# Prompt attention: the scores of both key heads issued side by side, maxima taken in pairs, four probability buffers

## The edit

TensorE issues the scores of a pair of units (both key heads) together, first both products, each with 64 rows of the array, then both masks; the pair waits for both exponentials of the pair before. VectorE weights both units of the last pair and then takes both maxima of the new one. A fourth probability buffer lies in a free part of another tile, and the exponential waits for the transposes of the unit four before.

```diff
-        pbuf = WOF[:, 0:3 * TP].rearrange("p (a n) -> p a n", a=3)
+        pbufs = [WOF[:, u * TP:(u + 1) * TP] for u in range(3)] + [H[:, 5 * PJW + 512:5 * PJW + 512 + TP]]
...
-                def scores(u):
-                    t, g, br, kv = unit(u)
+                def pair_scores(w):
+                    t, g, br, _ = unit(2 * w)
                     n = (t + 1) * P
-                    if u >= 2:
-                        pe.wait_ge(p_ready, at(l, 64, u - 1))
-                    r = slice(kv * HD, kv * HD + HD)
-                    mm(PS[:, u % 2, 0:n], qT[r, g, t * P:(t + 1) * P], kT[r, br, 0:n], True, False)
-
-                    mm(PS[:, u % 2, n - P:n], TRI[:, 1, :], TRI[:, 0, :], False, True).then_inc(sc_ready, 1)
+                    if w >= 1:
+                        pe.wait_ge(p_ready, at(l, 64, 2 * w))
+                    for kv in range(2):
+                        r = slice(kv * HD, kv * HD + HD)
+                        mm(PS[:, kv, 0:n], qT[r, g, t * P:(t + 1) * P], kT[r, br, 0:n], True, False)
+                    for kv in range(2):
+                        mm(PS[:, kv, n - P:n], TRI[:, 1, :], TRI[:, 0, :], False, True).then_inc(sc_ready, 1)
...
                 for u in range(64 + 3):
-                    if u < 64:
-                        scores(u)
+                    if u < 64 and u % 2 == 0:
+                        pair_scores(u // 2)
                     if 2 <= u < 66:
                         turn(u - 2)
...
-                        if u >= 3:
-                            act.wait_ge(pt_ready, at(l, 64, u - 2))
-                        af(pbuf[:, u % 3, 0:n], PS[:, u % 2, 0:n], ACT.Exp, bias=nmx[:, u:u + 1],
+                        if u >= 4:
+                            act.wait_ge(pt_ready, at(l, 64, u - 3))
+                        af(pbufs[u % 4][:, 0:n], PS[:, u % 2, 0:n], ACT.Exp, bias=nmx[:, u:u + 1],
                            accum_out=den[:, u:u + 1]).then_inc(p_ready, 1)
...
                 for u in range(64 + 4):
-                    if u < 64:
+                    if 2 <= u <= 64 and u % 2 == 0:
+                        weights(u - 2)
+                        weights(u - 1)
+                    if u < 64 and u % 2 == 0:
                         maxima(u)
-                    if 1 <= u <= 64:
-                        weights(u - 1)
+                        maxima(u + 1)
```

More of the change, by code:

```diff
@@ L994, in turn @@
                         last = nc.tensor.transpose(PS[:, 2 + u % 2, c * P:(c + 1) * P],
-                                                   pbuf[:, u % 3, c * P:(c + 1) * P], ident)
+                                                   pbufs[u % 4][:, c * P:(c + 1) * P], ident)
                     last.then_inc(pt_ready, 1)
@@ L1987, in weights @@
                     gt = C_GT + 3 * (4 * kv + g) + br + 1
-                    V.tensor_scalar(pbuf[:, u % 3, 0:n], pbuf[:, u % 3, 0:n], w8[:, u % 2:u % 2 + 1],
+                    V.tensor_scalar(pbufs[u % 4][:, 0:n], pbufs[u % 4][:, 0:n], w8[:, u % 2:u % 2 + 1],
                                     pj[:, t, gt:gt + 1], ALU.mult, ALU.mult).then_inc(weighted, 1)
```

## The program it belongs to

```python
def _masked_softmax(s, mask):
    s = jnp.where(mask, s.astype(jnp.float32), -1e30)
    return jnp.where(mask, jax.nn.softmax(s, axis=-1), 0.0)

def _attend(q, k, v, mask):
    s = jnp.einsum('btkgd,bskd->bkgts', q, k) * SCALE
    p = _masked_softmax(s, mask)
    return jnp.einsum('bkgts,bskd->btkgd', p.astype(v.dtype), v)

def _gate_merge(gates, o_c, o_s, o_w):
    f = lambda o: o.reshape(B, T, N_HEADS, HEAD_DIM)
    o = gates[..., 0:1] * f(o_c) + gates[..., 1:2] * f(o_s) + gates[..., 2:3] * f(o_w)
    return o.reshape(B, T, NSA_W)
```

## Where the time went without the edit

| what | value |
|---|---|
| median of three runs | 2821.88 us |
| span of the profiled execution | 2813.5 us |
| PE busy in the span | 2636.3 us (94%) |
| DVE busy | 1022.2 us (36%) |
| ACT busy | 720.6 us (26%) |
| layer 0, 717 to 745 us: PE busy, granted clock | 21.89 of 28.00 us, 0.88 |
| 745 to 775 us | 27.04 of 30.00 us, 0.89 |
| 775 to 805 us | 20.81 of 30.00 us, 0.78 |
| 805 to 835 us | 28.99 of 30.00 us, 0.88 |
| 835 to 857 us | 20.65 of 22.00 us, 1.00 |
| 857 to 875 us | 12.79 of 18.00 us, 0.77 |

### Its profile

The page is one execution under the profiler, slowest core; times in us unless marked ns, Lnnn a source line. Parts: engine busy times, 40 slices in busy tenths (PEclk is TensorE's granted clock), DMA queues, the critical chain, the costliest instruction groups (busy, mean ns, idle before and its releaser), DMA issues.

```text
span 2813.5 us, 49531 instructions
## 1 busy us (share of the span) xinstructions
PE 2636.3 (94%) x18108; PEld 2361.2 (84%) x18108; DVE 1022.2 (36%) x1883; ACT 720.6 (26%) x1134; POOL 318.6 (11%) x317
## 2 busy tenths in 40 slices
PE   8999999998888899999999999999988888999997
PEld 8999788897356889999999997888954568999996
DVE  2222121525554552232432212224365446322516
ACT  2121000422343342232332210004123423322323
POOL 0000000033222200002100000001242311000030
PEclk9999999997886899999999999999968859999998
DMA  4222543113422112222222234331153212222222
GB/s 150 90 81 83 160 137 113 62 62 105 161 74 78 54 67 90 89 101 83 87 85 81 88 117 150 127 96 62 41 165 126 81 46 76 75 81 84 107 82 98
DMA packets 110449, 267.11 MB, mean 95 GB/s; under 512 B 15395, under 2 KB 85186, under 8 KB 91330
## 3 DMA queue, kind: packets, MB, share of 16 engines
q1 hardware_dynamic: 100210, 234.26, 24.2%
q0 software_dynamic: 10080, 30.73, 3.4%
HBM read 259.20 MB, written 14.24 MB: 97 GB/s over the span
## 4 chain that ended last, share of the span: by engine, by line
PE 82%; DVE 5%; issue 4%; DVEq 2%; SPq 2%; ACT 2%; DMA 2%; POOLq 1%; PEldq 0%; PEld 0%; POOL 0%; ACTq 0%
PE PS L493 81%; DVEq L1496 2%; SPq L332 1%; DVE xs L1626 1%; PE PS L994 1%; DMA WO<-wo_dram 1%; DMA M<-slc_k_dram 1%; POOLq L431 1%; DVE Z L1632 1%; DVE sm L1978 0%; DVE x L1636 0%; DVE Z L1499 0%; POOLq L435 0%; DVE x L1499 0%; ACT WO L1160 0%
## 5 line engine op out<-in xcount | busy, mean ns | idle before, releaser
L493 PE MATMUL PS<-xs,wi_hi 128*128 128x272 f32 x5376 | 1012.2, 288 | 4.7 <-DVE wi_lo L1499 2.5
L493 PE MATMUL PS<-xs,wi_lo 128*128 128x272 f32 x2960 | 858.7, 290 | 0.0
L493 PEld LDWEIGHTS PS<-xs,wi_hi 128*128 128x128 f32 x5376 | 843.6, 188 | 5.5 <-issue 5.5
L493 PEld LDWEIGHTS PS<-xs,wi_lo 128*128 128x128 f32 x2960 | 562.0, 190 | 0.0
L422 POOL TENSOR_TENSOR wo_lo<-WO,wo_hi 128x2816 fp32r<-128x2816 f32 x20 | 125.8, 6290 | 1862.0 <-ACT wo_hi L1160 1862.0
L493 PE MATMUL PS<-H,WO 128*128 128x272 f32 x1408 | 331.0, 396 | 5.3 <-DMA WO<-wo_dram 3.8
L1499 DVE TENSOR_TENSOR wi_lo<-WI,wi_hi 128x2048 fp32r<-128x2048 f32 x81 | 185.7, 2292 | 413.3 <-ACT wi_hi L1160 413.3
L493 PEld LDWEIGHTS PS<-H,WO 128*128 128x128 f32 x1408 | 268.2, 192 | 66.0 <-issue 11.0
L493 PE MATMUL PS<-wo_hi,xs 128*128 128x352 f32 x960 | 239.3, 328 | 14.5 <-DVE xs L1626 8.2
L1160 ACT ACTIVATE wi_hi<-WI 128x2048 fp32r<-128x2048 f32 x81 | 155.1, 1915 | 331.1 <-DMA WI<-wi_dram 331.1
L493 PE MATMUL PS<-h_hi,wo_hi 128*128 128x272 f32 x704 | 202.8, 288 | 0.1
(11 more groups left out here) (205 smaller groups left out, 3059.9 us busy)
## 6 DMA issues: line engine op xcount, KB each, us to landing
WI<-wi_dram SPq DMA_DIRECT2D x96, 1024.0 KB, 4.9
WO<-wo_dram SPq DMA_DIRECT2D x42, 1408.0 KB, 6.0
M<-cmp_t_dram SPq DMA_DIRECT2D x256, 128.0 KB, 2.2
M<-slc_k_dram SPq DMA_DIRECT2D x128, 64.0 KB, 2.0
M<-slc_k_dram POOLq DMA_DIRECT2D x128, 64.0 KB, 2.3
M<-slc_v_dram SPq DMA_DIRECT2D x128, 64.0 KB, 2.1
M<-slc_v_dram POOLq DMA_DIRECT2D x128, 64.0 KB, 2.3
o_win_s_dram<-win_rows_dram POOLq DMA_DIRECT2D x2, 4064.0 KB, 4.0
```

What stands on the lines that cost most here:

```text
L493: return nc.tensor.matmul(out, lhsT, rhs, start=start, stop=stop, skip_group_check=True)
```

## Forecast, written ahead of the run

TensorE was taken to set the pace in the large query tiles, with loads binding from 832.5 us. Of 9 to 17.6 us saved a layer, 5 to 6 counted, 11 us in both: 2811 us, 8 in 10 between 2792 and 2832.

## Measured

Change in run time: -1.2%.

The changed kernel takes 2786.86 us (median of four runs, 2784.34 to 2795.24) beside 2820.06 us for the kernel before, measured with it. The ratio is 0.9876, 95% interval 0.9853 to 0.9899: 1.2% faster. The profiled executions have spans of 2813.5 and 2783.4 us, 30.1 us apart.

The account below looks back on a forecast made before the run.

Parts of the forecast that it names:

- Halves of the array do run together: Large-tile scores on TensorE: the two key heads overlap, saving 17.6 us a layer if full, 9 us if a quarter.
- where VectorE's work for the sample group paces the units, nothing is gained: Units where VectorE is busy with the sample group: the change was predicted to save no time there.
- the count of 5 to 6 us a layer out of 9 to 17.6: Part of the TensorE saving expected to reach the end, all before the release at 832.5 us; 11 us in both layers.
- The lockstep of the pair: Scores, both maxima, second exponential, only then the next scores; so not all of the TensorE saving reaches the end.
- The term for the 512-key pairs: Pairs at 512 keys: estimated 4.0 us a pair, against 4.4 us of TensorE work a pair before.
- Those 40 us stay as they are: Units 34 to 55, 832.5 to 873.1 us, run through issuing of loads: unchanged whatever scores cost, apart from starting earlier.
- The way to the slow side: No row-half overlap, lockstep costing 0.7 us more over 16 large pairs a layer: 22 us, 2844 us; slower given 0.22.

## Review

### Why the prediction was wrong

The direction was right, the size was not: 2811 us was forecast, with 2792 to 2832 as the range, and 2786.9 measured; 11 us of gain were forecast, and 33 came.

**The main cause of the gain** is the overlap of the two key heads' score products on the row halves of the array, together with VectorE's taking both maxima of a pair before anything else. With a mask put between the two products, so that they ran in turn, the kernel took 2816.9 us: 30 of the 33 us were gone. With the overlap kept and VectorE's old order put back it took 2805.4 us: 18.5 us were gone (in the profiled execution 3.8 of them lie ahead of the first unit, where the programs are alike, and are not put down to the order). With both put back it took 2815.6 us. The first of these runs had the lowest granted clock, 0.930 or 0.931 in eight of ten executions against 0.937 to 0.941 for the changed kernel. At 0.934 to 0.937 the kernels differ less: 2813.2 and 2815.8 us with the products in turn, 2795.2 for the changed kernel and 2797.3 for the same with three probability buffers, which cost nothing. So 16 to 21 us of the 30 are the overlap at nearly the same clock; the rest came with a lower clock, and whether the longer products caused that is open.

**"Halves of the array do run together": right, and fully.** The scores of 512 and 384 keys in one layer fell from 37.2 us of TensorE to 18.5, where the prediction had a saving between a quarter and a half. Two 512-key products took 1.06 us together, as long as one took alone (1.05 us with a mask between them). The Trainium skill, "TensorE: Matmul & The Clock Gate", Part 3 (packing small matmuls), says that products on different strips of the array's rows run concurrently. By that rule the saving is one product's whole time, and this trace agrees: 1.06 us for two. What suggested the overlap to the prediction, the products with values, was another case: their weights have all 128 rows and 64 columns (128*64 in their row), so they share the array by columns.

**The step that failed: "where VectorE's work for the sample group paces the units, nothing is gained",** and with it the count of 5 to 6 us a layer out of 9 to 17.6. Before unit 34 the layers saved 16.9 and 12.7 us, and 8.8 and 6.5 us of that in the pairs at units 20 to 26, where VectorE does that work.

- For the overlap alone the step was right: with the products in turn the pairs at units 20, 22 and 24 of layer 0 took 7.00, 7.47 and 5.36 us, beside 7.00, 7.47 and 5.16 in the changed kernel and 9.03, 7.54 and 8.04 before. What it put at nothing is the joint issue of a pair's scores and VectorE's new order. The timeline of the kernel before shows at units 24 and 25 what the joint issue removes (start us, us, engine, line, operation):

```profile
800.16 0.56 DVE L1978 TENSOR_REDUCE sm<-PS 128x1 f32<-128x384 f32 x1 [0.18 <-issue]
...
802.37 1.55 PE L493 MATMUL PS<-WO,H 128*64 128x128 f32 x12 [1.64 <-ACT WO L1160]
...
803.85 1.65 PE L493 MATMUL PS<-M 64*128 64x384 f32 x2
...
805.75 0.56 DVE L1978 TENSOR_REDUCE sm<-PS 128x1 f32<-128x384 f32 x1 [4.41 <-PE PS L493]
```

  Unit 25's scores stand behind products with values, for which TensorE waits 1.64 us until ScalarE has copied; VectorE idles 4.41 us until these scores, 1.65 us at half clock, are done. In the changed kernel they are issued with unit 24's, ahead of that wait, and both maxima stand in one row:

```profile
792.32 1.02 DVE L1981 TENSOR_REDUCE sm<-PS 128x1 f32<-128x384 f32 x2
```

  The pair at unit 24 of layer 0 took 5.1 to 5.6 us in every kernel with the joint issue that was run, with the overlap or without it and with VectorE's old order or its new one. The pair at unit 26 took from 6.3 to 11.6 us in different kernels and layers, with between 0 and 7.1 us of it at half clock, so its saving of 3.9 and 2.0 us is put down to no part.
- VectorE's new order had no term in the sum. The lockstep of the pair does cost time, as the prediction said, above all where the sample group's work comes between the two maxima: with the overlap and the old order the pairs at units 18 and 22 took 7.78 and 9.19 us, against 6.13 and 7.54 in the kernel before. Both maxima ahead of that work repay it (6.13 and 7.47). When only the weights, and not this work, stood between the maxima, the kernel took 2792.9 us, so 12.5 of the order's 18.5 us hang on the place of the sample group's work.
- The term for the 512-key pairs, 4.0 us a pair instead of 4.4, was too small. The eight pairs at units 0 to 14 took 50.9 us in layer 0 and 53.4 in layer 1, against 57.4 and 58.0 before, so 0.8 and 0.6 us a pair were saved. With the products in turn they took 59.6 and 59.5 us, more than before: here the saving does hang on the overlap.
- The clock had no term. From unit 6 to unit 34 of both layers, 61.4 us ran at a granted clock of 0.50 before (half of 2.4 GHz) and 37.5 after. Of the 29.9 us that the units saved, 16.4 lie in pairs that ran at full clock in both executions, 13.5 in the others. How much of the latter the clock alone gave is open.

**"Those 40 us stay as they are": right.** From unit 34 to unit 62 a layer took 58 to 60 us in every kernel that was run. In the changed kernel this stretch is bound even longer: the chain runs through GpSimd's loads from 801.9 us, behind unit 26, to the last landing at 859.6. In layer 0 the pairs at units 34 to 46 save 4.2 us, and the pair at unit 48 gives back 4.3.

**The way to the slow side** (no overlap and 0.7 us a pair of lockstep, 2844 us) did not come up: even with the overlap taken out and the pair's wait kept the kernel took 2816 to 2817 us, no slower than before. The fourth buffer, of which the prediction said nothing, gave nothing: with three buffers 2787.1 us.

### What to carry to other kernels

Before a stretch is written off as paced by another engine, look at each part of the change there by itself: in the pairs at units 20 to 24 the overlap gave 0.2 us in both layers together, but issuing a pair's scores in one step and taking both maxima ahead of VectorE's other work gave 9.2 us there, with the products in turn. When two steps are joined into a lockstep, see what each in-order engine does between the two halves of the pair; work that stood there harmlessly now holds up the whole pair, and moving it behind the second half was worth 12.5 of the 33 us here. Find the stretch that is bound by loads first: nothing that was done to the units moved its 58 to 60 us a layer. And compare the granted clocks before sizes of some us are read from medians: VectorE's order, which by the medians was worth nothing without the overlap, was worth 4 to 10 us without it in executions at nearly the same clock.

### What the hardware showed that was not expected

The overlap of the row halves was complete for float32 products that are recorded as two matrix multiplications each: two products of 512 columns took 1.06 us, their records starting in twos, and one took 1.05. Within one kernel the time moved with the mean granted clock of TensorE: with the products in turn and VectorE's old order it took 2808.2 us at 0.939 and 2822.8 at 0.934, and the kernel before 2813.6 us at 0.939 and 2828.3 at 0.932. The time at half clock within the units differs between kernels with the same products: in the profiled executions 143.4 us with the products in turn and VectorE's new order (2814.9 us) and 105.6 with the old order (2808.2 us). Why is not shown.
